# Eight hand-overs between stages, each with its own order of evictions, weight splits, turns and root of the row sums

## The edit

The common order is taken apart. Six functions, one for each kind of hand-over on ScalarE and on VectorE, list by hand when each eviction, square, `hi`, `lo` and half split is issued. On TensorE some turns move: the last piece is turned inside the first product of the mixer or cross-attention, `rs_row` comes after the second product in place of the first, and a feed-forward block that follows another one takes two turns between its first products. In a feed-forward block's last step the split of the next slot comes behind the activation of both token tiles. The broadcast reciprocal (128x256) becomes one of 128x2 and a copy.

```diff
-            def turn_piece(g, part, l, i, slot_end=False):
+            def turn_piece(g, part, l, i):
                 b = XB.claim(pe, ("seam", g, i))
                 x_made(pe, part, l, i)
                 for c in range(4):
                     mm = pe.transpose(b[:, c * P:(c + 1) * P], piece(i)[:, c * P:(c + 1) * P], ident)
-                    if c == 0 and slot_end:
-                        mm.then_inc(slots_done, 1)
                 mm.then_inc(S("seam_turned"), 1)
 ...
                 if i == 3:
                     done(mm)
-            def dense(key, rhs=h_cut, g=None, ready=None, middle=None, after_seam=None):
+            def dense(key, rhs=h_cut, g=None, ready=None, middle=None, after_seam=None, last_turn=None):
                 b = m2(DB.claim(pe, key))
                 w = cut(slot_of(key), k=KD)
 ...
                         pe.wait_ge(h_ready, 4 * NORMS.index(g) + k // 2 + 1)
                     if ready and m == 0 and k % 2 == 0:
                         pe.wait_ge(S(ready[0]), ready[1] + k // 2 + 1)
+                    if last_turn and (m, k) == (0, 1):
+                        last_turn()
                     if after_seam and m == 0 and k % 4 == 0:
                         XB.was_read(pe, ("seam", after_seam, k // 2 + 1))
                     if m == 0 and k == KD // 2:
 ...
-            def ffn(which, l, incoming, outgoing, last_turns):
+            def ffn(which, l, incoming, outgoing, turns, last_turns):
 ...
                         def between(n, tt):
                             if f == 0 and (n, tt) == (0, 0):
-                                turn_piece(g, *incoming, 3)
+                                for i in turns:
+                                    turn_piece(g, *incoming, i)
                             if f and (n, tt) == (0, 1):
                                 turn_fa(f - 1)
 ...
                             for b in range(4):
                                 for i in range(2):
                                     mm = down(i, b)
-                                done(mm)
-                                if b:
-                                    turn_piece(outgoing, which, l, b - 1, slot_end=(b == 3))
+                                if b < 3:
+                                    done(mm)
+                                else:
+                                    mm.then_inc(slots_done, 1)
+                                if 1 <= b <= 2:
+                                    turn_piece(outgoing, which, l, b - 1)
                             for i in last_turns:
                                 turn_piece(outgoing, which, l, i)
 ...
             for i in range(3):
                 turn_piece("norm_ffn10", "moe_acc", 0, i)
             for l in range(LAYERS):
-                ffn("ffn1", l, ("ffn2", l - 1) if l else ("moe_acc", 0), f"norm_mix{l}", (3,))
+                ffn("ffn1", l, ("ffn2", l - 1) if l else ("moe_acc", 0), f"norm_mix{l}", (2, 3) if l else (3,), (2,))
 ...
                 for i in range(10):
-                    dense((("mix_in", l), i), after_seam=f"norm_mix{l}" if i == 0 else None)
                     if i == 0:
+                        dense((("mix_in", l), 0), after_seam=f"norm_mix{l}",
+                              last_turn=lambda: turn_piece(f"norm_mix{l}", "ffn1", l, 3))
+                    else:
+                        dense((("mix_in", l), i))
+                    if i == 1:
                         rs_row(f"norm_mix{l}")
                     if i == 4:
                         pe.wait_ge(S("kk_sq"), l + 1)
 ...
                 row_pair(("mix_out", l, 1), mix_slots[2:4], [DB.claim(pe, (("mix_rows", l), 2 + tt)) for tt in range(TT)], h_cut,
                      between=early_turns(f"norm_cross{l}", "mix_rows"))
-                for i in (2, 3):
-                    turn_piece(f"norm_cross{l}", "mix_rows", l, i)
+                turn_piece(f"norm_cross{l}", "mix_rows", l, 2)
                 for i in range(4):
-                    dense((("x_q", l), i), mn_cut, after_seam=f"norm_cross{l}" if i == 0 else None)
                     if i == 0:
+                        dense((("x_q", l), 0), mn_cut, after_seam=f"norm_cross{l}",
+                              last_turn=lambda: turn_piece(f"norm_cross{l}", "mix_rows", l, 3))
+                    else:
+                        dense((("x_q", l), i), mn_cut)
+                    if i == 1:
                         rs_row(f"norm_cross{l}")
                 b = XB.claim(pe, ("xnorm", l, "q", 0))
 ...
             def row_roots(g):
+                act.wait_ge(S("row_sum"), SEAMS.index(g) + 1)
+                act.activation(row_root, row_sum, ACT.Sqrt, bias=eps_col, scale=1.0 / D).then_inc(S("row_root"), 1)
+            def rows_squared():
                 act.drain().then_inc(S("rows_squared"), 1)
-                prime(cutter, after_seam[g])
-                act.wait_ge(S("row_sum"), SEAMS.index(g) + 1)
-            def late_norm(g, part, l, each=None, hi=h_hi):
-                for i in range(4):
-                    if each:
-                        each(i)
-                    x_made(act, part, l, i)
-                    row_square(i)
-                    seam_hi(g, i, hi)
+            def rs_by_token(g, key):
+                cut_ahead(cutter, (key, 0))
+                b = x_ready(act, "rs_row", g)
+                read(copy(rstd[:, :], b[:, 0:T]))
 ...
+            def ffn_to_ffn(g, part, l):
+                key = after_seam[g][0]
+                cutter.upto(SN[key, 0])
+                for i in range(2):
+                    seam_square(part, l, i)
+                    seam_hi(g, i, h_hi)
+                cutter.upto(SN[key, 1])
+                seam_square(part, l, 2)
+                for i in (2, 3):
+                    seam_hi(g, i, h_hi)
+                seam_square(part, l, 3)
+                rows_squared()
                 row_roots(g)
-                act.activation(row_root, row_sum, ACT.Sqrt, bias=eps_col, scale=1.0 / D).then_inc(S("row_root"), 1)
-                if g.startswith(("norm_mix", "norm_cross")):
-                    b = x_ready(act, "rs_row", g)
-                    read(copy(rstd[:, :], b[:, 0:T]))
+            def ffn_to_mix(g, part, l):
+                key = ("mix_in", l)
+                cutter.upto(SN[key, 0])
+                for i in range(2):
+                    seam_square(part, l, i)
+                    seam_hi(g, i, h_hi)
+                for i in (2, 3):
+                    seam_hi(g, i, h_hi)
+                for i in (2, 3):
+                    seam_square(part, l, i)
+                rows_squared()
+                cutter.upto(SN[key, 1])
+                row_roots(g)
+                rs_by_token(g, key)
+            def rows_out(g, slots, part, l, following, hi):
+                cutter.upto(SN[(slots, l), 3])
+                seam_square(part, l, 0)
+                seam_hi(g, 0, hi)
+                seam_square(part, l, 1)
+                cutter.upto(following, 0)
+                seam_hi(g, 1, hi)
+                cutter.upto(following)
+                seam_square(part, l, 2)
 ...
+            def mix_to_cross(g, l):
+                key = ("x_q", l)
+                rows_out(g, "mix_out", "mix_rows", l, SN[key, 0], mn_hi)
+                for i in (2, 3):
+                    seam_hi(g, i, mn_hi)
+                seam_square("mix_rows", l, 3)
+                rows_squared()
+                cutter.upto(SN[key, 1])
+                row_roots(g)
+                rs_by_token(g, key)
+            def cross_to_ffn(g, l):
+                key = after_seam[g][0]
+                rows_out(g, "x_o", "x_rows", l, SN[key, 0], h_hi)
+                for i in (2, 3):
+                    cutter.upto(SN[key, 1], i - 2)
+                    seam_hi(g, i, h_hi)
+                seam_square("x_rows", l, 3)
+                rows_squared()
+                row_roots(g)
 ...
                     if f:
                         hi_of(f - 1)
                     for tt in range(TT):
-                        if tt:
+                        if tt and f < FSTEPS - 1:
                             cut_ahead(cutter, (key, 1))
                         rows_done(act, key, SN[key, 1], tt)
                         if f + tt == 0:
                             act.wait_ge(S("rs_made"), SEAMS.index(g) + 1)
                         b = DB.bank((which, l, "gu", f, tt))
                         act.activation(sg[:, f % 2, tt, :], b[:, 0:256], ACT.Silu, scale=rs[:, tt:tt + 1]).then_inc(S("silu"), 1)
+                cut_ahead(cutter, (key, 1))
                 hi_of(FSTEPS - 1)
 ...
                     act.activation(moe_squares[:, i, :], XB.bank(("moe_acc", i))[:, :], ACT.Square,
                                    accum_out=moe_sums[:, i:i + 1]).then_inc(S("moe_squared"), 1)
+                cutter.upto(SN[key, 0], 0)
                 moe_square(0)
+                cutter.upto(SN[key, 0])
+                moe_square(1)
+                seam_hi(g, 0, h_hi)
+                moe_square(2)
```

(180 more changed lines are left out.)

## The computation

```python
def rms_norm(x, g):
    y = x * lax.rsqrt(jnp.mean(x * x, axis=-1, keepdims=True) + RMS_EPS)
    return y * g
def swiglu(x, w_in, w_out):
    gate, up = jnp.split(x @ w_in, 2, axis=-1)
    return (jax.nn.silu(gate) * up) @ w_out
def second_block(x, mem, ...):
    # x: 256 tokens x 1024, float32; DEPTH_2 = 2, D_FF = 2816
    for l in range(DEPTH_2):
        x = x + 0.5 * swiglu(rms_norm(x, norm_ffn1[l]), ffn1_wi[l], ffn1_wo[l])
        h = rms_norm(x, norm_mix[l])
        p = h @ w_in[l]                       # 1024 x 2688
        ...                                   # three mixers: rwkv7, chunk attention, pooling
        x = x + jnp.concatenate([y_a, y_b, y_c], axis=-1) @ w_out[l]
        x = x + memory_cross_attention(rms_norm(x, norm_cross[l]), rms_norm(mem, norm_mem[l]), ...)
        x = x + 0.5 * swiglu(rms_norm(x, norm_ffn2[l]), ffn2_wi[l], ffn2_wo[l])
    return x
def reference(...):
    x = first_block(...)                      # LRU and Hyena mixers, then a mixture of 16 experts
    return second_block(x, mem, ...)
```

## Baseline

| | |
|---|---|
| time, median of 3 runs | 2671.59 us (2668.44 to 2672.74) |
| profiled execution | 2673.11 us, span 2671.2 us |
| busy: PE, PEld, DVE, ACT | 2328.3 (87%), 1652.4 (62%), 1076.2 (40%), 858.1 (32%) us |
| granted TensorE clock, mean | 0.927 of full |
| DVE `w_lo` split of half a slot (L2010) | x436, mean 1221 ns |
| ACT `w_hi` split of half a slot (L1532) | x436, mean 1048 ns |
| stretch 1357 to 2671 us | the second block, where all eight hand-overs and the final turn are |

### Its profile

The page is one execution under the profiler, slowest core; times in us unless marked ns, Lnnn a source line. Parts: engine busy times, 40 slices in busy tenths (PEclk is TensorE's granted clock), DMA queues, the critical chain, the costliest instruction groups (busy, mean ns, idle before and its releaser), DMA issues.

```text
span 2671.2 us, 37311 instructions
## 1 busy us (share of the span) xinstructions
PE 2328.3 (87%) x15288; PEld 1652.4 (62%) x15288; DVE 1076.2 (40%) x1677; ACT 858.1 (32%) x1348; POOL 77.1 (3%) x87
## 2 busy tenths in 40 slices
PE   7998998777777777777789999899999999889999
PEld 7995583332333322222258888787887888778887
DVE  7767751000010000000035565555555557555554
ACT  4573131010111000000044445355445445544543
POOL 0000021000000000000000001000000000200000
PEclk9999999788788888888899998999999999899999
DMA  6443089999999999999975541134555553033553
GB/s 246 164 145 129 22 328 424 425 425 426 425 425 425 424 425 425 425 426 425 424 277 189 189 160 70 68 124 142 189 189 196 187 188 140 33 112 110 174 188 112
DMA packets 133202, 669.15 MB, mean 251 GB/s; under 512 B 10826, under 2 KB 14069, under 8 KB 89168
## 3 DMA queue, kind: packets, MB, share of 16 engines
q1 hardware_dynamic: 127760, 650.14, 63.0%
q0 software_dynamic: 3008, 12.96, 1.4%
q10 hardware_dynamic: 2304, 4.20, 0.4%
HBM read 662.01 MB, written 5.24 MB: 250 GB/s over the span
## 4 chain that ended last, share of the span: by engine, by line
PE 55%; DMA 20%; SPq 8%; DVE 6%; issue 3%; ACT 3%; DVEq 2%; POOLq 1%; ACTq 0%; POOL 0%
PE psd L641 20%; PE psd L635 10%; PE psx L641 8%; DMA ring<-in_w_up 8%; SPq L2873 7%; DMA ring<-in_w_down 5%; DMA hx<-in_w_down 3%; DMA ring<-in_w_gate 3%; PE psd L1002 2%; DVE w_lo L2010 2%; PE psx L1054 1%; DVE scr L2010 1%; PE psd L1039 1%; ACT w_hi L1532 1%; PE psx L1291 1%
## 5 line engine op out<-in xcount | busy, mean ns | idle before, releaser
L2010 DVE TENSOR_TENSOR w_lo<-ring,w_hi 128x1024 fp32r<-128x1024 f32 x436 | 514.7, 1221 | 418.6 <-ACT w_hi L1532 415.8
L1532 ACT ACTIVATE w_hi<-ring 128x1024 fp32r<-128x1024 f32 x436 | 436.1, 1048 | 495.4 <-PE psd L641 253.3
L641 PE MATMUL psd<-w_hi,h_cut 128*128 128x512 f32 x1536 | 483.2, 396 | 10.0 <-DVE w_lo L2010 6.5
L635 PE MATMUL psd<-h_cut,w_hi 128*128 128x256 f32 x1824 | 338.4, 288 | 10.2 <-DVE h_cut L2010 7.6
L641 PEld LDWEIGHTS psd<-w_hi,h_cut 128*128 128x128 f32 x1536 | 284.6, 189 | 68.9 <-DVE w_lo L2010 8.2
L641 PE MATMUL psd<-w_lo,h_cut 128*128 128x512 f32 x768 | 300.7, 392 | 0.0
L635 PEld LDWEIGHTS psd<-h_cut,w_hi 128*128 128x128 f32 x1824 | 289.6, 195 | 13.7 <-issue 11.8
L635 PE MATMUL psd<-h_cut,w_lo 128*128 128x256 f32 x912 | 260.9, 286 | 0.0
L641 PE MATMUL psx<-w_hi,halves 128*128 128x512 f32 x704 | 217.9, 391 | 0.0
L1521 ACT ACTIVATE scr<-psd 128x512 f32<-128x512 f32 x48 | 28.6, 596 | 566.7 <-PE psd L1017 361.9
L2010 DVE TENSOR_TENSOR scr<-psd,scr 128x512 f32<-128x512 f32 x20 | 13.8, 690 | 436.5 <-PE psd L1002 436.4
(11 more groups left out here) (390 smaller groups left out, 2929.0 us busy)
## 6 DMA issues: line engine op xcount, KB each, us to landing
ring<-in_ffn_wi SPq DMA_DIRECT2D x88, 1024.0 KB, 5.3
scr<-in_w_gate SPq DMA_DIRECT2D x48, 1024.0 KB, 19.7
scr<-in_w_down SPq DMA_DIRECT2D x48, 1024.0 KB, 22.4
scr<-in_w_up SPq DMA_DIRECT2D x48, 1024.0 KB, 26.9
ring<-in_ffn_wo SPq DMA_DIRECT2D x44, 1024.0 KB, 4.9
ring<-in_w_gate SPq DMA_DIRECT2D x32, 1024.0 KB, 19.0
ring<-in_w_up SPq DMA_DIRECT2D x32, 1024.0 KB, 26.7
ring<-in_w_down SPq DMA_DIRECT2D x32, 1024.0 KB, 22.9
```

What stands on the lines that cost most here:

```text
L635: mm = pe.matmul(o, w[u], a[:, v, :], start=start and i == 0, stop=stop and i == 2, **kw)
L641: mm = pe.matmul(o, a[:, u, :], w[v], start=start and i == 0, stop=stop and i == 2)
L1532: act.activation(hi, src, ACT.Copy).then_inc(hi_cut, 1)
L2010: return dve.tensor_tensor(o, a, b, op)
```

## Expected

The prediction took TensorE to bound the kernel, idle only in short waits for VectorE at eight hand-overs. Its terms summed to about 32 us, less 2 for new small waits, giving 2641 us, between 2633 and 2655.

## On the chip

Run time went down by 1.5%.

The changed kernel took 2633.44 us (median of 4 runs, 2625.44 to 2635.28) against 2670.02 us before: a ratio of 0.9851, 95% interval 0.9832 to 0.987. That is 36.6 us less by the medians and 39.8 us (34.7 to 44.9) by the ratio. Set against the 2671.59 us on which the forecast was made, the ratio gives 2631.8 us, just under the range of 2633 to 2655; its interval, 2626.7 to 2636.9, reaches into the range. The saving was put at 30.6 us.

What follows compares the result with a forecast made beforehand.

Steps and rivals of the forecast that it cites:

- VectorE's queue order holds TensorE: At the eight hand-overs, TensorE waits for VectorE, held by a weight split though the eviction's data is ready; about 32 us.
- about 0.7 us of new wait: Feed-forward to mixer, twice: an estimated 0.7 us lost as turn 2 and the first split of rows come close on VectorE.
- the first waits out of mixer and cross-attention: Mixer to cross-attention and cross-attention to feed-forward, each twice: the first wait, 1.62 us each time, goes.
- The terms: Savings claimed for the feed-forward blocks and each kind of hand-over, mostly sums of TensorE's waits; together about 32 us.
- 1.06 us: Each of four feed-forward blocks waits this long for the last gated tile behind one split; moving it saves 4.2 us.
- The hand-over from the experts: Mixture to feed-forward: the second slot's 3.45 us wait goes, and slow first products give perhaps 1 more; 4.5 us.
- Mixer to cross-attention: Twice: 1.62 us of eviction wait, about 1.5 for the row of roots, some 0.9 of small waits; 2 x 4.0 = 8 us.
- The 2 us taken off for new waits: Over the whole kernel, an allowance for new small waits, subtracted from the saving of about 32 us.
- The rival: Strict orders give each of eight hand-overs two 1.2 us waits, none of the old going: about 2691 us; slower, chance 0.03.

## Afterwards

### Why the direction was right and the range too high

The main cause of the measured outcome: TensorE no longer waits at the hand-overs for VectorE to finish a weight split ahead of an eviction, to start a split too late, or to take a wide reciprocal of the roots. Its waits there fell from 33 with 37.4 us to 10 with 5.3 us. With the splits alone put back ahead of the first evictions of seven hand-overs, the changed kernel took 2645.78 us, 12.3 us more, and seven waits of 1.59 us stood in its trace again. The measured ratio gives 2631.8 us, 1.2 us below the range of 2633 to 2655, less than the interval of the measurement (2626.7 to 2636.9); against the 30.6 us that were forecast, 36.6 (by the medians) to 39.8 us (by the ratio) were saved, and that has a cause.

- **That VectorE's queue order holds TensorE, and that each wait can go: right.** With the gating alone moved ahead of the split the feed-forward stretches at full clock shrank by 1.22 to 1.30 us each. With the row of roots moved one product later and its wide reciprocal replaced, its four waits, 6.48 us, went without a new one; which of the two did it isn't shown, and an estimated 1.2 us of each wait is the reciprocal (1.75 us before, 0.53 with the copy).
- **That out of a feed-forward block about 0.7 us of new wait would stand: right.** The trace after has 0.60 and 0.25 us there.
- **That the first waits out of mixer and cross-attention would go whole: right.** 1.62 us four times before, none after.
- **The terms were mis-sized: each wait was counted at its bracket.** This is the step that failed. In the forecast 1.06 us was worth 1.06; measured it was worth 1.27. Ten waits of 10.6 us at full clock gave 13.0 us. The trace shows most of the reason: a 128x512 product is drawn 0.39 us long, but in a stream the next one starts 0.23 us after it, so the bracket begins 0.16 us after the moment at which the next could have begun. The last product before the 1.94 us wait started at 2014.97, the turn at 2017.30: 2.33 us, of which 0.23 are needed, so 2.10 were lost. Where only the first evictions were put back, 1.75 to 1.77 us came back for 1.59. Behind the wait of 1.02 us the next two products took another 0.1 us more than in the stream. At 0.2 us each, 23 waits are 4.6 us. On the Trainium skill's page "TensorE: Matmul & The Clock Gate", section "Step-by-step: what each phase is for", one product's drain overlaps the next one's fill, so that a stream goes by its columns and not by a product's whole length; the 0.39 and 0.23 us here agree.
- **Two terms were somewhat small.** The hand-over from the experts was put at 4.5 us and was worth about 5.2, of which 0.2 are counted above: 3.45 us of wait, and a stretch behind it at a granted clock of 0.76 that is at 1.00 without the wait. Mixer to cross-attention was put at 4.0 us each, with the wait for the roots taken as 1.5; it is 1.73, and the five waits there are 4.3 us. The Trainium skill's page "Perfetto Trace Analysis", section "Matmul Optimizations", has it that matmuls should run back to back in batches since the engine scales its power with its use; the trace agrees in part. The clock was low behind the waits of 2.30 and 3.45 us (0.79 and 0.76), but with the experts' hand-over alone reordered it was 1.00 behind one of 2.65 us, and low ahead of it.
- **The 2 us taken off for new waits were not needed.** The new ones are 0.60 + 0.25 twice and 0.25 twice, 2.2 us in all, and 1.4 of these had been taken off already. The brackets of 0.43 us out of the cross-attention, 0.9 us together, were left out of the sum.

The forecast's terms, 32.1 us, less the 2 us were 30.1 us. With these it becomes 30.1 + 4.6 + 0.5 + 0.6 + 1.2 + 0.9, about 38 us, against 36.6 us by the medians and 39.8 by the ratio. The rival, in which each hand-over gets two new waits of 1.2 us, didn't come about in the change; a small form of it did where only the first eviction was moved: 1.00 us came back at turn 2, three times, because half a split stood ahead of eviction 2. The full change has no such wait: its edit puts that half behind the last eviction on the way to a mixer, and between two feed-forward blocks takes turn 2 later.

### What to carry to other kernels

Where several engines pass a stage on in fixed orders, look at each instruction that ends a wait, and at what stood ahead of it in its own queue while its data was ready: here a 2.36 us split, issued ahead of an eviction of 0.7 us, cost TensorE 1.6 us seven times (once 1.9). Count a pipelined engine's wait from start to start and not by the idle time drawn. Add up parts by their waits in the traces, in stretches at one clock, since ratios of whole runs with intervals 5 to 9 us wide can't be added when the parts are of 4 to 13 us. And look at where a low clock fell on both sides: a stretch that starts just behind it looks faster than it is.

### What the runs showed of the hardware that was not expected

The granted clock made stretches of unchanged instructions differ. The first cross-attention stage, which two of the kernels did not touch, took 78.56 us before, 75.66 us with the gating moved and 77.28 us with the experts' hand-over changed, at a granted clock of 0.93, 0.98 and 0.96; the second mixer took 181.82, 184.40 and 181.46 us, at 0.96, 0.94 and 0.96. Two of the three feed-forward stretches at full clock repeat within 0.1 us where nothing in them or at their ends was changed: the last one took 195.47, 195.49 and 195.49 us before, with the experts' hand-over changed and with the row of roots moved, the middle one 191.13, 191.18 and 191.20. The first of the three took 197.56, 197.22 and 197.26 us. Its closing wait was 1.94 us before and 1.59 in the other two: VectorE's split ahead of the eviction began some 0.35 us later behind its `w_hi`, at the same clock. Why is not known. Why the clock falls at one place in one run and at another in the next was not tried.
